# Constants split and moved between load queues, modulation pieces moved in VectorE's order, and unread products added behind the sums of four norms

**Trace summary.** One profiled execution on the slowest core, in us unless ns is written; L12 is line 12 of the kernel. 1 busy time (PEld: TensorE's weight loads), 2 busy tenths in 40 slices (PEclk: granted clock), 3 DMA queues, 4 the chain that ended last, 5 costly groups with the idle time before them and its releaser, 6 DMA issues. The chain is left out here.

```text
span 2362.2 us, 32354 instructions
## 1 busy us (share of the span) xinstructions
PE 2120.8 (90%) x13656; PEld 1397.2 (59%) x13657; DVE 685.8 (29%) x1232; ACT 456.7 (19%) x930; POOL 0.2 (0%) x4
## 2 busy tenths in 40 slices
PE   5898899989978998999997879997898899789997
PEld 2687688867865443444432325432444787578886
DVE  1574324326632111020121211121212564631112
ACT  1132100012322111111121211121212314610001
POOL 0000000000000000000000000000000000000000
PEclk7999999989996999999999999999999799999999
DMA  8654467736331985877989999989997183024440
GB/s 323 216 195 147 178 247 284 252 97 215 122 118 66 359 314 191 299 271 291 335 296 405 409 406 365 343 295 405 376 357 249 72 293 117 1 90 146 157 160 18
DMA packets 221670, 559.86 MB, mean 237 GB/s; under 512 B 12752, under 2 KB 111824, under 8 KB 212048
## 3 DMA queue, kind: packets, MB, share of 16 engines
q1 hardware_dynamic: 214528, 547.26, 63.9%
q10 hardware_dynamic: 6992, 10.33, 1.3%
HBM read 556.50 MB, written 1.05 MB: 236 GB/s over the span
## 5 line engine op out<-in xcount | busy, mean ns | idle before, releaser
L1333 PE MATMUL ps<-hT,ring 128*128 128x256 f32 x1408 | 316.9, 384 | 21.5 <-PEq L443 13.7
L1333 PEld LDWEIGHTS ps<-hT,ring 128*128 128x128 f32 x1408 | 269.9, 193 | 64.8 <-issue 16.1
L1689 PE MATMUL ps<-ring,experts_xg 128*32 128x256 f32 x4608 | 269.8, 387 | 19.5 <-ACT experts_u L1851 8.2
L1893 DVE TENSOR_TENSOR experts_h<-experts_h,experts_u 128x1024 f32<-128x1024 f32 (+1 forms) x64 | 67.0, 1088 | 648.7 <-ACT experts_h L1854 648.7
L1689 PEld LDWEIGHTS ps<-ring,experts_xg 128*32 128x32 f32 x4608 | 156.0, 112 | 127.2 <-issue 30.7
L1682 PE MATMUL ps<-ring,experts_xg 128*64 128x512 f32 (+1 forms) x768 | 159.1, 551 | 39.1 <-DMA ring<-in_moe_w 26.0
L1746 PE MATMUL ps<-ring,experts_hT 128*32 128x512 f32 x1152 | 170.0, 593 | 0.0
L1696 PE MATMUL ps<-ring,experts_xg 128*128 128x512 f32 x352 | 160.5, 609 | 9.4 <-issue 6.2
L1346 PE MATMUL ps<-ffn_h,ring 128*128 128x256 f32 x704 | 159.1, 379 | 0.0
L647 PE MATMUL ps<-hT,ring 128*128 128x256 f32 (+1 forms) x704 | 143.0, 390 | 9.7 <-PEq L443 6.8
L1346 PEld LDWEIGHTS ps<-ffn_h,ring 128*128 128x128 f32 x704 | 133.7, 190 | 18.1
(11 more groups left out here) (413 smaller groups left out, 2185.9 us busy)
## 6 DMA issues: line engine op xcount, KB each, us to landing
ring<-in_moe_w SPq DMA_DIRECT2D x336, 1024.0 KB, 6.4
ring<-in_ada_w SPq DMA_DIRECT2D x48, 1024.0 KB, 7.1
ring<-in_w_in SPq DMA_DIRECT2D x33, 1024.0 KB, 7.2
ring<-in_ffn_w SPq DMA_DIRECT2D x33, 1024.0 KB, 10.2
ring<-in_w_ada SPq DMA_DIRECT2D x24, 1024.0 KB, 7.1
ring<-in_w_up SPq DMA_DIRECT2D x22, 1024.0 KB, 5.0
ring<-in_w_out SPq DMA_DIRECT2D x12, 1024.0 KB, 7.0
ring<-in_w_down SPq DMA_DIRECT2D x11, 1024.0 KB, 4.8
```

The costliest lines, as they stand in the source:

```text
L1333: mm = pe.matmul(up(i, j), w[:, k, (i % CT) * P:(i % CT + 1) * P], K.hT[:, k, :], start=(k == 0), stop=(k == KT - 1))
L1689: mm = pe.matmul(K.ps[32 * j:32 * j + 32, 4 + r // 2, (r % 2) * 256:(r % 2 + 1) * 256], xg[:, k, 32 * t:32 * t + 32], w[:, kk, 256 * c:256 ...
L1893: v = dve.tensor_tensor(h[:, T, 0:w_], h[:, T, 0:w_], u_sb[:, T, 0:w_], ALU.mult)
```

**Old kernel.**

- median of 3 runs: 2366.25 us (2362.29 to 2368.12)
- profiled execution: 2363.97 us, span 2362.2 us
- TensorE busy: 2120.8 us, 90% of the span
- VectorE busy: 685.8 us, 29%
- ScalarE busy: 456.7 us, 19%
- granted TensorE clock, mean: 0.957
- moved: 559.86 MB, mean 237 GB/s

**Task.**

```python
def adaln(x, g, shift, scale):
    return rmsnorm(x, g) * (1 + scale[:, None, :]) + shift[:, None, :]
...
    for l in range(DEPTH):
        mod = jax.nn.silu(c) @ ada_w[l] + ada_b[l]
        sh_m, sc_m, g_m, sh_f, sc_f, g_f = jnp.split(mod, 6, axis=-1)
        hn = adaln(x, mix_norm_g[l], sh_m, sc_m)
        (a_q, a_k, a_v, b_qd, b_kvd, b_kr, c_q, c_k, c_v,
         c_qi, c_ki, c_wi, d_q, d_k, d_v) = jnp.split(hn @ w_in[l], IN_SPLITS, axis=-1)
...
        y = jnp.concatenate([o_a, o_b, o_c, o_d], axis=-1) @ w_out[l]
        x = x + g_m[:, None, :] * y
        hn = adaln(x, ffn_norm_g[l], sh_f, sc_f)
...
        x = x + g_f[:, None, :] * f
```

**Modification.** The constants are loaded in two parts: identity and ones (256 columns) on ScalarE's queue, the rest on SyncE's queue behind nine ring items. xT goes on SyncE's queue ahead of the ring; the rows go behind eleven items. The sums of the first norm stand after two pieces instead of four, and wait for the ones alone. A semaphore `const_in` is waited for before the flips and the band additions of the mixers. In `phase_mixer` a piece is taken after each of the first three groups of index adds, the two pieces before `bias(0)` are dropped there, and the two before `high(8)` stand after `out(9)`. `keep_busy` adds products that nothing reads, into an unused bank of PSUM: seven after the sums of fnorm0, mnorm1 and fnorm2, twelve after those of the second mixer's norms.

```diff
+FIRST = 256
...
-    def issue(self, sp):
-
-        end = min(self.taken + RING, len(self.items))
+    def issue(self, sp, end=None):
+
+        end = end or min(self.taken + RING, len(self.items))
...
                 act.dma_start(K.vec[:], A["vecs"]).then_inc(s("vec"), 16)
-                act.dma_start(K.xT[:], A["xT"].rearrange("(k p) t -> p k t", p=P)).then_inc(s("x"), 16)
-                act.dma_start(K.ca[:], A["const_a"]).then_inc(s("const"), 16)
-                act.dma_start(K.row[:], bass.AP(tensor=A["rows"].tensor, offset=0, ap=[[0, P], [1, WIDTH_R]]))\
-                   .then_inc(s("const"), 16)
+                act.dma_start(K.ca[:, 0:FIRST], A["const_a"][:, 0:FIRST]).then_inc(s("ones"), 16)
...
-                act.wait_ge(s("const"), 32)
...
-                for k in range(4):
+                for k in range(2):
                     piece(k)
-                pe.wait_ge(s("const"), 32)
+                pe.wait_ge(s("ones"), 16)
...
-                for k in range(4, KT):
+                for k in range(2, KT):
                     piece(k)
...
+                sp.dma_start(K.xT[:], A["xT"].rearrange("(k p) t -> p k t", p=P)).then_inc(s("x"), 16)
+                st.issue(sp, KT + 1)
+                sp.dma_start(K.ca[:, FIRST:], A["const_a"][:, FIRST:]).then_inc(K.const_in, 16)
+                st.issue(sp, KT + 3)
+                sp.dma_start(K.row[:], bass.AP(tensor=A["rows"].tensor, offset=0, ap=[[0, P], [1, WIDTH_R]]))\
+                  .then_inc(K.const_in, 16)
                 st.issue(sp)
...
+def keep_busy(K, pe, n):
+
+    for _ in range(n):
+        pe.matmul(K.ps[:, 7, :], K.a("ident"), K.a("alibi")[:, 0:512], start=True, stop=True)
...
                 mm.then_inc(s("sum"), 1)
+                keep_busy(K, pe, busy)
...
                 def flips():
+                    pe.wait_ge(K.const_in, 32)
                     pe.wait_ge(s("band"), 16 * NT)
...
                 mod(2)
+                dve.wait_ge(K.const_in, 32)
...
                 mod(2)
                 adds(0)
+                mod(1)
                 adds(1)
                 mod(1)
                 adds(2)
...
                     .then_inc(s("ms"), 1)
+                mod(1)
                 adds(3)
...
-                mod(2)
                 bias(0)
...
                 bias(9)
-                mod(2)
                 high(8)
...
                 out(9)
+                mod(2)
...
-        phase_norm(K, f"mnorm{l}", K.xT, K.hT, K.gain[l][:, 0, :], K.mod[l][:, 0, 0:8])
+        phase_norm(K, f"mnorm{l}", K.xT, K.hT, K.gain[l][:, 0, :], K.mod[l][:, 0, 0:8], busy=7)
...
+                keep_busy(K, pe, 12)
...
-        phase_norm(K, "fnorm0", K.xT, K.hT, K.gain[0][:, 1, :], K.mod[0][:, 0, 24:32])
+        phase_norm(K, "fnorm0", K.xT, K.hT, K.gain[0][:, 1, :], K.mod[0][:, 0, 24:32], busy=7)
...
-        phase_norm(K, "fnorm2", K.xT, K.hT, K.gain[2][:, 1, :], K.mod[2][:, 0, 24:32])
+        phase_norm(K, "fnorm2", K.xT, K.hT, K.gain[2][:, 1, :], K.mod[2][:, 0, 24:32], busy=7)
```

More of the change, by code:

```diff
@@ L431, in _, with phase_norm @@
             def _(sp):
+                sp.dma_start(K.xT[:], A["xT"].rearrange("(k p) t -> p k t", p=P)).then_inc(s("x"), 16)
[4 more added lines that the diff above has]
+                  .then_inc(K.const_in, 16)
                 st.issue(sp)
-def phase_norm(K, name, src, dst, gain, shift, out=None, arrived=None):
+def keep_busy(K, pe, n):
+    for _ in range(n):
+        pe.matmul(K.ps[:, 7, :], K.a("ident"), K.a("alibi")[:, 0:512], start=True, stop=True)
+def phase_norm(K, name, src, dst, gain, shift, out=None, arrived=None, busy=0):
     nc = K.nc
@@ L2919, in build @@
         K.band = A["band"]
+        K.const_in = ctx.enter_context(nc.semaphore("const_in"))
         K.second_in = ctx.enter_context(nc.semaphore("second_in"))
```

**Forecast.** TensorE was taken as busy 90% of the span but waiting where the change acts; gains of 11 + 10 + 5.5 + 6 + 3.5 = 36 us, less 2 for late loads, gave 2332 us, range 2319 to 2347.

**Outcome.** Change in run time: -1.6%.

The changed kernel took 2326.15 us (median of 5 runs, 2324.50 to 2337.77) against 2366.25 us: a ratio of 0.9841, 95% interval 0.9814 to 0.9867, some 40 us less. Ratios and their intervals are taken over all fast runs of both kernels, so they differ a little from the quotient of the medians. The profiled execution is the slowest of the five, 2337.77 us with a span of 2336.0 us; its mean granted clock is 0.965, against 0.957 before and 0.970 to 0.972 in the other four.

The account below looks back on a forecast made before the run.

Parts of the forecast that it names:

- The two waits of mixer 0: Mixer 0: freeing the slot of va's weights earlier gives 10 us, moving two pieces behind the last output 5 to 6.
- Mixer 1 was to give nothing: Mixer 1: it has no stalls like those of mixer 0, so no gain was counted there.
- The start: Start: with xT loaded ahead, the sums hide under the loads and the last modulation piece is done 11 us earlier.
- an earlier last piece is an earlier mixer: Start, into mixer 0: the last modulation piece being done 11 us earlier was counted as 11 us off the kernel.
- the 31.3 us forecast: Start: the last modulation piece lands near 29.4 us and is done near 31.3 us.
- The norms: Norms: seven unread products at each of three return about 2 us apiece; twelve behind the second norms, 3 to 4 net.
- the twelve products keep the clock up for the gates: Behind the second norms: twelve products overrun the 9.04 us gap a little, yet gain 3 to 4 us net.
- The 2 us taken off for late loads: Whole kernel: 2 us subtracted from the summed gain for loads arriving late behind the earlier start.

Follow-up runs that it names:

- a second set of runs: The changed kernel, unaltered, run again beside its separate parts on one chip: 2332.06 us, ratio 0.9866 against the kernel before.
- the whole: The changed kernel with start, order of pieces and unread products all changed, against the kernel before: 2326.15 us at first, 2332.06 us when run again.

**Why the prediction was right in time, and what its terms were worth.**

The forecast was 2332 us, 2319 to 2347, and 2326.15 us was measured; a second set of runs gave 2332.06 us. The direction and the sum held; most of the terms did not have the size, or the behaviour, that was forecast.

**The main cause.** TensorE stood twice in mixer 0 behind VectorE's modulation pieces: 11.06 us for the weights of va (a value projection), whose ring slot was freed late, and 6.13 us for a copy that two pieces of 4.73 us together delayed. With the order of the pieces changed alone, the load of va's weights was issued at 86.35 us instead of 105.05, TensorE was 20.8 us ahead late in mixer 0, and the kernel took 2337.47 us against 2364.51 (ratio 0.9881); the loads of the start alone gave 2357.77 us (0.9965), the unread products alone 2355.14 us (0.9967). With only the pieces between the index adds moved, the first wait went, the second stayed at 6.13 us, and the kernel took 2348.58 us against 2366.79 us.

**That the sum came out so close is in part luck.** In the first profile of the change, 26.2 us shorter than before, the earlier start gave 5.1 us of the 11 forecast and mixer 0 19.7 us instead of 15.5. The stretches from the norms with unread products to the next norm or the end lost 1.7 us, the 1.3 us of mixer 1 (below) included, where 9.5 us were to be gained, and 3.1 us came in the routing and the experts, which no part touches. In the second profile those stretches gave 4.1 us and the untouched work 7.9.

**The two waits of mixer 0 were put at 10 + 5.5 us; they gave 12.7 + 7.0.** The mechanism, a slot freed earlier and two pieces moved under the projections, was right. The term was too small since it counted the waits alone; the low clock behind va's wait was named and given no time. In the profile of before, TensorE came out of each wait at half clock (the granted clock was 0.65 from 100 to 110 us and 0.66 from 200 to 210 us), and the products behind va took 5.13 us instead of 3.62, those behind the late wait 4.05 instead of 2.81 and 1.94 instead of 1.08. Without the waits these go too. With the order of the pieces changed alone TensorE gained 11.2 us at va's products and 1.5 us in them, then 4.9 us at the late wait, of which 1.17 us is left, and 2.1 us in the products behind it; the 1.1 us that are left of the 20.8 came ahead of both. The Trainium skill, in "TensorE: Matmul & The Clock Gate", section "Part 1: The HAM clock gate", says that the clock is gated by how busy the array has been of late; by that rule a wait costs more than its length, and the rows behind both waits agree.

**Mixer 1 was to give nothing.** It gave 1.3 us in the first profile, from the projections of qlat to the sums of fnorm1: a wait of 1.21 us for the first batch's exponentials went, where the new order no longer has two pieces ahead of that batch's bias on VectorE. The wait is there in all three profiles with the old order and in none of the five with the pieces moved between the adds.

**The start was put at 11 us; 5 to 7 were left.** The step that failed is that an earlier last piece is an earlier mixer. The last piece was done at 29.06 us, earlier than the 31.3 us forecast. But the phase ends only when SyncE has issued its loads, at 37.6 us, so that mixer 0 started 9.2 us earlier. Moving the slow-looking load of the rows to ScalarE's queue left the start of mixer 0 at 38.23 us, with 7.51 us of issue at the next load instead: the profile puts the busy share of the DMA engines at 1.03, that is full, from 30 to 38 us, which agrees with SyncE waiting for them to drain but doesn't show it. The Trainium skill, in "DMA: Bandwidth & Descriptors", section "Issuing engines are not separate DMA queues", says that loads from any engine run on the same 16 DMA engines and that issuing from several saves only the time to issue; the run with the rows moved agrees. Then the clock took 4.1 us more: the first projections lost 0.8 us, and the eight-column products and the flips behind them, which ran at full clock before, lost 3.3 us at a lower clock (0.66 from 52 to 62 us), with TensorE busy all along. No wait stands in that stretch (TensorE is busy 10.00 of the 10.00 us), so a fall is not what the rule of the Trainium skill named above would lead one to expect; the measurement decides, and its cause stays open. With the start changed alone the same showed, 9.1 us at the first projection and 5.4 at those of qlat, the next behind the flips, and the kernel was 6.7 us faster by the medians.

**The norms were put at 6 + 3.5 us; less of it, and in one profile nothing, lasted to the next norm.** With the unread products alone, TensorE came 1.9 us (fnorm0), 1.2 us (mnorm1), 3.0 us (the second norms) and 3.0 us (fnorm2) sooner to a landmark shortly behind each norm, 9.1 us in all; against three other profiles without the products fnorm2 gives 1.4 us. But the stretches from these norms to the next one or to the end took 993.6 us before, 987.5 us with the products alone, and 995.2 and 989.5 us in two profiles of the whole. Two steps failed. One is that time gained behind a norm stays gained: from the sums of fnorm0 to those of mnorm1 it took 262.9 us before and 264.0 us with the products alone. TensorE waited 9.0 to 9.5 us for weights there in the four profiles with the products and 7.8 to 8.4 us in the four without, and the 32 products behind the first of these waits took 8.86 us in all four with them, against 7.17 us in three of the four without and 8.68 us in the other. The other step is that the twelve products keep the clock up for the gates: the 16-column products that follow lost the full clock again; with the products alone the first 32 took 3.71 us and the next 32 took 6.18 us, against 6.98 and 6.99 us before.

**The 2 us taken off for late loads.** No weights of mixer 0 came late. The longer waits for weights stand in the first feed-forward, and they come with the unread products, not with the earlier start: from the first products with the down weights to the sums of mnorm1 it took 236.6 us before, 236.9 with the start changed alone, 239.6 with the products alone, and 240.0 and 241.7 in two profiles of the whole.

**What isn't explained.** The medians of the parts sum to 43.1 us; the whole gave 32.4 us beside them, where the interval of its ratio leaves 28 to 36 us, and 40.1 us in the first set. Some of the difference lies in work that no part touches: routing and experts are 1.1, 3.2 and 4.0 us shorter in the profiles of the three parts than in that of before, so a sum of parts counts such differences three times. The experts took 1067.5 us in the profile of before and 1060.0 to 1066.1 us in seven others. What moves low-clock stretches there from execution to execution wasn't tried.

**What to carry to other kernels.**

Look for an engine that frees ring slots or copies operands only after optional work of its own: here taking that work in its idle stretches cost nothing that the traces show, and each wait removed from TensorE gave back its length and the half clock behind it (12.7 us for a wait of 11.06, 7.0 for one of 6.13). An earlier end of a loading phase is worth only what its last issuer allows: see which engine the phase's end waits for, and whether it waits on busy DMA engines. Count what unread products give up to the next norm, not to the next group of products: 1.9 us behind fnorm0 were gone again in a feed-forward that waits for weights.

**What the runs showed of the hardware.**

The granted clock fell while TensorE was busy without a gap, in the eight-column products and the flips (0.66 from 52 to 62 us), after it had been 1.00 from 48 to 52 us; in the profile of before it was 0.76 in mixer 0's first ten microseconds, from 47 to 57 us, and then 1.00 from 57 to 67 us, over the same stretch of work. The flips took 4.94 to 5.35 us in the four profiles with the earlier start, and without it 2.83 us in three and 4.51 us in the fourth (the unread products alone). The time to issue a load isn't a property of the load: the rows took 0.46 us on ScalarE's queue early in the start and 7.52 us on SyncE's queue behind eleven ring items, and in their absence a piece of weights took 7.51 us there.
